# Neighbourhood attention's values computed with tokens on partitions, and a group's four items weighed in one run

## The chip, the cores and the metric

The kernel runs on one core of one Trainium2 chip. The metric is device time in microseconds of one execution. The five engines are TensorE (PE in the rows, its weight loads PEld), VectorE (DVE), ScalarE (ACT), GpSimd (POOL) and SyncE (SP, which here only issues DMAs).

## The reference

One trunk layer is applied to a prompt of 512 tokens and a sample of 1024, side by side 1536 tokens of 1024 features in fp32. Cut to what the change touches:

```python
n = _rmsnorm(h, attn_norm[i])
proj = n @ w_in[i]
qa, ka, va, qb, kb, vb = jnp.split(proj, splits, axis=-1)
out_a = _gqa_blocked(...)              # group A: 8 q heads, 2 kv heads
out_b = _neighbourhood_attention(qb.reshape(b, s, N_HEADS_B, HEAD_DIM), kb..., vb..., rpb_b[i])
mixed = jnp.concatenate([_rmsnorm(out_a, out_norm_a[i]), _rmsnorm(out_b, out_norm_b[i])], axis=-1)
h = h + mixed @ w_out[i]
...
# in _neighbourhood_attention, for each grid row of 64 tokens: 8 rows of keys, 16 columns around each query
sc = jnp.einsum('bqhd,bikhd->bhqik', q_row, k_strip) * scale + bias[None]
sc = jnp.where(col_ok[None, None, :, None, :], sc, -jnp.inf)
p = jax.nn.softmax(sc.reshape(b, h, GRID_W, kh * GRID_W), axis=-1)
return jnp.einsum('bhqik,bikhd->bqhd', p, v_strip)
```

The MLP, the layer's input embedding and the last norm follow. They are not touched.

## The kernel before

Features lie on partitions and tokens along the free axis. Every engine has its own program, written out by hand for each stage; semaphores join them, and nothing is reordered afterwards. So the order on an engine is the order in the source, and an engine that waits holds all that stands behind. An fp32 product is made of three fp32r ones (`three_pass`, L332 to L335): stationary operand and moving operand are each split into a high and a low part.

**Stage one** (0 to 340 us) is the input projection: 18 weight tiles of 128 output features, in nine bodies of two, weight slot 0 and slot 1. A tile is three groups of 512 tokens, each 8 blocks of features times three passes: 72 matmuls of 128x512, into PSUM banks 0 to 5. The weight of a later tile is loaded by SyncE (`load_weight`, L303, tile `raw`), scaled by the norm's gain on GpSimd (`scale_weight`, L310), and split into `WH` on ScalarE (`split_hi`, L325) and `WL` on VectorE (`split_lo`, L329). VectorE takes the results out of the banks and multiplies them by the tokens' reciprocal root mean square (`out_plain`, L803). For queries and keys of group B ScalarE writes the high part (L675) and VectorE the low one (L786); SyncE stores them to `heads` and `qkl`, and the value tiles, in full, to `qkv`. Group A's heads have their norm and rotation in between (`qsl`, L750, is read by TensorE in L566).

At the end of this stage SyncE's list has the last stores of heads and keys (L464, L466), group A's first loads (L962, L998), and only then the last two raw weights (L303).

**Group A** (340 to 573.5 us) is the grouped-query attention of the first half of the features.

**Group B** (573.5 to 713.3 us) has four pairs of heads. A pair has 24 items: two heads, three groups of 512 queries (256 keys wide for the first, 384 for the others), four columns. A block of keys, VROWS = 4 grid rows of 64 columns, is read through four overlapping windows of 32 columns. Items are run in steps, where TensorE does, at step m:

- the scores of item m+2 (L1216, L1217), into the banks 0 and 1;
- the turning of item m's probabilities (L1308), which ScalarE copies to `PF` (L1403);
- at odd m the weighing of two items with their values (`weigh_both`, L1332), 8 or 12 records;
- at m a multiple of 4 the reciprocal sums of the group before (`norm_row`, L1316), which ScalarE spreads (L1408);
- at some steps the turning of one block of values (`values_b`, L1199): four transposes from `vraw` into bank 3, copied to `VF` by ScalarE or VectorE.

VectorE adds the bias table and takes the row maximum (L1506), ScalarE takes the exponential (L1395). SyncE loads, for a pair, the bias tables (L1067), `vraw` (L998, one DMA of 768 KB), and queries and keys of head 0 and head 1 (L970, L958, with masks in the first pair, L993 and L994).

**Behind** (713.3 to 2060 us) come the output projection, the MLP and the input embedding.

The program below shows the functions that the change touches, with the profile's line numbers.

Of the kernel before, what the change touches and what calls it, by code (L numbers as in the profile page):

```python
# [27 lines left out]
P = 128  # L28
# [77 lines left out]
def build(nc, a):  # L106
    ctx = ExitStack()
    with ctx:
# [82 lines left out]
        qsh = nc.alloc_sbuf_tensor_at("qsh", [P, 2, GT], F32R, offset=c.at)  # L191
        accx = c("accx", [2, GT])
# [14 lines left out]
        PF = nc.alloc_sbuf_tensor_at("PF", [P, 2, 3, 2 * P], F32, offset=probs_home)  # L207
        VF = [nc.alloc_sbuf_tensor_at(f"VF{n}", [P, len(NA_LEFT), P], F32, offset=probs_home + (6 + 2 * n + 2 * (n > 2)) * KB) for n in range(VBLOCKS)]
# [154 lines left out]
        def rms_recip(dve, call, n):  # L363
            dve.wait_ge(st_std, call)
            nc.vector.reciprocal(tok_r[:, 0:n], tok_std[:, 0:n]).then_inc(st_r, 1)
# [11 lines left out]
        def rms_row(act, number, bank, dst):  # L377
# [14 lines left out]
        BODIES = N_IN // 2  # L392
        PART = {(i, slot): "vqk"[(row - NA_TILES) % 3]
                for i in range(BODIES) for slot, row in ((0, 2 * i), (1, NA_TILES + i if i < NA_TILES else 2 * i + 1))
                if slot or i >= NA_TILES}
        ROW = {(i, slot): (2 * i + slot if i >= NA_TILES else NA_TILES + i) for i, slot in PART}
# [6 lines left out]
        def stores_before(i, slot):  # L403

            return sum({"v": 16, "q": 64, "k": 80}[PART[x]] for x in PART if x[1] == slot and x[0] < i)
        g_ld, begun, k_hi, k_lo, mk_ld, mk_hi, mk_st = (sem(x) for x in ("g_ld", "begun", "k_hi", "k_lo", "mk_ld", "mk_hi", "mk_st"))
# [28 lines left out]
        POOLED = KT - 2  # L435

        def s1_sync(sp):
# [14 lines left out]
            def store_plain(i, slot):  # L452
# [4 lines left out]
                else:  # L457
# [3 lines left out]
                    n = (row - NA_TILES - 1) // 3 * 2 + is_key  # L461
# [10 lines left out]

            store_plain(0, 1)
            for i in range(1, BODIES):
                if i < BODIES - 1:
                    load_weight(sp, i * 2 + 2, 0)
                    load_weight(sp, i * 2 + 3, 1)
                if i >= NA_TILES:
                    store_plain(i, 0)
# [10 lines left out]
                if i == NA_TILES + 1:  # L490
# [8 lines left out]
                    load_values("A", 0)  # L499
# [36 lines left out]
        def s1_tensor(pe):  # L536
# [12 lines left out]
            def spread(g):  # L549
                rms_spread(pe, g + 1, 0, g + 1, ROWBANK, g if g else None)  # L550
# [49 lines left out]

            def body(i):
# [15 lines left out]
            with pe.Fori(NA_TILES + 1, BODIES) as i:  # L617
                for second in range(2):
                    for g in range(G):
                        main(i, g, second)  # L620

        def s1_scalar(act):
# [61 lines left out]

            def body(i):
# [2588 lines left out]
```

## Time and profile before

| | |
|---|---|
| median of three runs | 2060.61 us (2057.25 to 2061.07) |
| the profiled execution's own time | 2061.84 us |
| its span in the trace | 2060.1 us |
| TensorE busy over the span | 2006.7 us, 97% |
| VectorE, ScalarE, GpSimd | 1442.2, 837.9 and 489.6 us |
| mean granted clock of TensorE | 0.987 |

The busy share is a mean over stages with different limits. How to read the rows further down: a timeline row is start, duration, engine, source line, operation, result<-operands, shape, and in brackets the idle time before it with what released it. The ends of TensorE's matmuls are modelled, so an interval from start to start is the safer measure. The granted clock is a share of 2.4 GHz, the upper one of two levels; 1.2 GHz is the lower.

### The profile page before, as it was taken

To read this page: it belongs to the slowest core of one execution; us is meant where nothing else is said; L and a number is where in the kernel's file an instruction comes from. 1 tells how busy PE (TensorE), PEld (TensorE's weight loads), DVE (VectorE), ACT (ScalarE), POOL (GpSimd) and SP (SyncE) were. 2 spreads that over 40 slices of the span, in tenths; PEclk is the share of its full clock that TensorE was granted. 3 is DMA by queue.
4 is the path that set the end of the run, shared out by engine and by line. 5 is a ranking of instruction groups with operands and counts; after the bars stand their busy time and mean duration, and the time that the engine had idled before them with its cause. 6 is when DMAs were issued, how large, how long until landed. Compare 5 with 4: busy or idle time off the path is not lost.

```text
span 2060.1 us, 28702 instructions
## 1 busy us (share of the span) xinstructions
PE 2006.7 (97%) x9858; PEld 1603.2 (78%) x9858; DVE 1442.2 (70%) x1806; ACT 837.9 (41%) x1336; POOL 489.6 (24%) x339
## 2 busy tenths in 40 slices
PE   8999999999999999999999999999999999999996
PEld 6778887655667788788888888888888887887885
DVE  6799834888867866797656755665678876974546
ACT  6232212444467821354433443443345333354223
POOL 4113112767732133201211221122100000122101
PEclk9999999999999999999999999999999999999998
DMA  5152666521178342202222122222246433550003
GB/s 189 44 165 87 210 173 177 112 46 23 32 184 176 70 180 75 93 25 91 84 92 92 56 92 87 93 70 92 92 174 229 169 123 138 182 186 30 33 31 123
DMA packets 96729, 227.47 MB, mean 110 GB/s; under 512 B 26768, under 2 KB 27152, under 8 KB 96656
## 3 DMA queue, kind: packets, MB, share of 16 engines
q1 hardware_dynamic: 95792, 225.38, 35.4%
q10 hardware_dynamic: 864, 1.13, 0.2%
q8 instruction: 44, 0.72, 0.2%
q14 instruction: 29, 0.24, 0.0%
HBM read 156.75 MB, written 69.73 MB: 110 GB/s over the span
## 4 chain that ended last, share of the span: by engine, by line
PE 77%; DVE 9%; issue 6%; ACT 3%; DMA 2%; POOL 1%; SPq 1%; ACTq 0%; DVEq 0%; POOLq 0%
PE ps L333 22%; PE ps L334 22%; PE ps L335 22%; PE ps L1298 2%; DVE qstd L755 1%; PE ps L1244 1%; PE ps L1252 1%; DMA raw<-in_w 1%; DVE qt L768 1%; POOL key_sum L1154 1%; PE ps L1229 1%; PE ps L1332 1%; DMA KLB<-qkl 1%; PE ps L1308 1%; PE ps L1216 1%
## 5 line engine op out<-in xcount | busy, mean ns | idle before, releaser
L333 PE MATMUL ps<-NH,WH 128*128 128x512 f32 x840 | 336.6, 401 | 17.5 <-DVE WL L738 9.0
L334 PE MATMUL ps<-NL,WH 128*128 128x512 f32 x840 | 333.0, 396 | 0.0
L335 PE MATMUL ps<-NH,WL 128*128 128x512 f32 x840 | 333.0, 396 | 0.0
L333 PE MATMUL ps<-NH,AH 128*128 128x512 f32 x528 | 205.7, 390 | 0.0
L335 PE MATMUL ps<-NH,AL 128*128 128x512 f32 x528 | 205.6, 389 | 0.0
L334 PE MATMUL ps<-NL,AH 128*128 128x512 f32 x528 | 205.6, 389 | 0.0
L333 PEld LDWEIGHTS ps<-NH,WH 128*128 128x128 f32 x840 | 161.4, 192 | 55.8 <-DVE NL L732 8.7
L335 PEld LDWEIGHTS ps<-NH,WL 128*128 128x128 f32 x840 | 161.2, 192 | 34.5
L334 PEld LDWEIGHTS ps<-NL,WH 128*128 128x128 f32 x840 | 161.5, 192 | 32.8
L2274 POOL TENSOR_TENSOR S_raw<-A_raw 128x512 f32<-128x512 f32 x40 | 53.0, 1326 | 425.1 <-PE ps L335 377.7
L334 PE MATMUL ps<-ZS 128*128 128x512 f32 x300 | 116.8, 389 | 0.0
L335 PE MATMUL ps<-ZS 128*128 128x512 f32 x300 | 116.8, 389 | 0.0
L333 PE MATMUL ps<-ZS 128*128 128x512 f32 x300 | 116.8, 389 | 0.0
L333 PEld LDWEIGHTS ps<-NH,AH 128*128 128x128 f32 x528 | 99.2, 188 | 20.7 <-DVE AL L1799 0.2
L335 PEld LDWEIGHTS ps<-NH,AL 128*128 128x128 f32 x528 | 99.2, 188 | 20.6
L310 POOL TENSOR_TENSOR raw<-raw,gains 128x1024 f32<-128x1024 f32 x31 | 67.2, 2174 | 201.3 <-DMA raw<-in_w 201.3
L334 PEld LDWEIGHTS ps<-NL,AH 128*128 128x128 f32 x528 | 99.2, 188 | 20.4
L1497 DVE TENSOR_REDUCE nmax<-ps 128x1 f32<-128x1024 f32 (+1 forms) x96 | 97.0, 1041 | 25.1 <-PE ps L1229 24.6
L1154 POOL TENSOR_TENSOR key_sum<-key_sum,PT 128x512 f32<-128x512 f32 x80 | 110.9, 1386 | 7.6
L2677 DVE TENSOR_TENSOR u_a<-u_a,ps 128x512 f32<-128x512 f32 x40 | 27.3, 684 | 104.0 <-PE ps L335 104.0
L1415 ACT ACTIVATE PT<-ps 128x512 f32<-128x512 f32 x160 | 87.0, 595 | 31.1 <-PE ps L1252 30.9
L334 PE MATMUL ps<-HR,SH 128*128 128x512 f32 x240 | 93.4, 389 | 0.0
(295 smaller groups left out, 4489.2 us busy)
## 6 DMA issues: line engine op xcount, KB each, us to landing
raw<-in_w SPq DMA_DIRECT2D x58, 512.0 KB, 4.3
A_raw<-in_wu SPq DMA_DIRECT2D x84, 256.0 KB, 2.7
act<-ca SPq DMA_DIRECT2D x22, 768.0 KB, 3.3
RA<-in_w SPq DMA_DIRECT2D x12, 768.0 KB, 6.2
xst<-in_xT SPq DMA_DIRECT2D x24, 256.0 KB, 3.4
H<-in_xT SPq DMA_DIRECT2D x8, 768.0 KB, 8.7
RB<-act SPq DMA_DIRECT2D x8, 768.0 KB, 5.7
out_yT<-H SPq DMA_DIRECT2D x24, 256.0 KB, 2.1
```

What stands on the lines that cost most here:

```text
L310: nc.gpsimd.tensor_tensor(v, v, g, ALU.mult).then_inc(w_sc, 1)
L333: nc.tensor.matmul(out, wh, xh, start=first, stop=False, skip_group_check=onto)
L334: nc.tensor.matmul(out, wh, xl, start=False, stop=False, skip_group_check=onto)
L335: return nc.tensor.matmul(out, wl, xh, start=False, stop=last, skip_group_check=onto)
L755: nc.vector.reciprocal(qstd[:, g % 2, :], qstd[:, g % 2, :]).then_inc(q_rec, 1)
L768: nc.vector.tensor_tensor(qt[dst, 1, :], qn[src, g % 2, :], rope_s[src, tab], ALU.mult).then_inc(q_part, 1)
L1154: nc.gpsimd.tensor_tensor(acc, one, PT[:, b % 2, kb, :], ALU.add).then_inc(p_sum, 1)
L1298: nc.tensor.matmul(bank[cols(half, DH), 0:HALF_Q], VA[s][:, window("A", 4 * b)[0] // P + kb, :], PT[:, b % 2, kb, cols(half, HALF_Q)], sta ...
L1415: nc.scalar.activation(PT[:, b % 2, kb, :], ps[:, 4 + kb % 2, :], ACT.Exp, scale=-1.0).then_inc(a_exp, 1)
L1497: nc.vector.tensor_reduce(nmax[:, m:m + 1], score_bank(m, w), AXX, ALU.min).then_inc(m_done, 1)
L2274: nc.gpsimd.tensor_tensor(S_raw[:, x, :], one, two, op).then_inc(s_sum, 1)
L2677: nc.vector.tensor_tensor(out, one, ps[:, bank, :], ALU.add).then_inc(combo, 1)
```

## The change

Values of group B: the weight tiles are reordered so that the four value tiles are the last (14 to 17). They are no longer computed like the others. 24 token tiles follow the last other tile: for each of two weight pairs, 12 blocks of 128 tokens are the stationary operand and two value tiles, 256 columns, the moving one; 24 matmuls each. ScalarE takes a tile out of its bank with the tokens' factor as a scale (`value_scaled`), into one of six buffers, and SyncE stores it by two DMAs to `values`, where a token's features lie together. With value tiles gone from the earlier bodies, key and query tiles take their places there.

In group B the values are then loaded, block by block and window by window (`load_block`), as TensorE reads them, so `vraw`, the transposes and their copies go. Reciprocals and both weighings of a group stand in one run at every fourth step (`weigh_group`). Scores are made three items ahead (`LEAD`), in the banks 0, 1 and 3, and `PF` has four buffers.

```diff
+        def value_tile(x):                       # TensorE, stage one
+            i, t = divmod(x, TOKEN_TILES)
...
+            if x < VALUE_BUFS:
+                pe.wait_ge(b_ev if x >= G else a_ev, 3 * (VALUE_BODY - 1) + x % G + 1)
+            else:
+                pe.wait_ge(vt_out, x - VALUE_BUFS + 1)
+            wh, wl = value_weights(VALUE_BODY + i)
+            out = ps[:, x % VALUE_BUFS, 0:2 * P].rearrange("p (a n) -> p a n", a=2)
+            for k in range(KT):
+                mm = three_pass(out, NH[:, k, cols(t, P)], NL[:, k, cols(t, P)], wh[:, :, cols(k, P)], wl[:, :, cols(k, P)], k == 0, k == KT - 1)
...
-            with pe.Fori(NA_TILES + 1, BODIES) as i:
-                for second in range(2):
-                    for g in range(G):
-                        main(i, g, second)
+            for x in range(VALUES):
+                value_tile(x)
...
+        def value_scaled(x):                     # ScalarE, stage one
...
+            if x >= VALUE_BUFS and x % HALF_BUFS == 0:
+                values_stored(act, x // HALF_BUFS % 2, x // VALUE_BUFS)
...
+            nc.scalar.activation(value_out[:, x % VALUE_BUFS, :], ps[:, x % VALUE_BUFS, 0:2 * P], ACT.Copy, scale=tok_r[:, t:t + 1]).then_inc(vt_out, 1)
...
+            for x in range(VALUES):
+                value_scaled(x)
+                if x in (1, 3):
+                    value_hi(2 * VALUE_BODY + 2 + x // 2)
...
+            def store_values(x):                 # SyncE, stage one
+                sp.wait_ge(vt_out, x + 1)
+                for r in range(P // GRID):
...
+                    nc.sync.dma_start(dst, value_out[cols(r, GRID), x % VALUE_BUFS, :].rearrange("p (a n) -> p a n", a=2)).then_inc(vt_st[x // HALF_BUFS % 2], 16)
...
-            load_values("B", 0)                  # SyncE, first pair of group B
+            for n in range(3):
+                load_block(0, n)
             load_queries("B", 0, 0)
             load_keys("B", 0, 0)
...
+            sp.wait_ge(pv_done, NPAIR_A * 6 - 1)
+            load_block(0, 3)
+            load_block(0, 4)
             load_queries("B", 0, 1)
             load_keys("B", 0, 1)
             load_masks(1)
+            sp.wait_ge(pv_done, NPAIR_A * 6)
+            load_block(0, 5)
             with sp.Fori(1, NPAIR_B) as i:       # later pairs
                 load_table(i, 0)
-                load_values("B", i)
...
                     if s == 0:
                         load_table(i, 1)
+                        weighed(i, 4)
+                        load_block(i, 0)
+                        load_block(i, 1)
+                weighed(i, 5)
+                load_block(i, 2)
+                weighed(i, 6)
+                for n in range(3, VBLOCKS):
+                    load_block(i, n)
...
-                if m >= 3:                       # TensorE, group B
-                    weigh_step(kind, p, m, before)
-                if m % 4 == 0 and m:
-                    norm_row(kind, p, m // 4 - 1)
-                if i is not None:
-                    new_values(kind, p, m, after, values_b)
+                if m % 4 == 1 and m > 4:
+                    weigh_group(p, m // 4 - 1)
+                elif m == 1 and before == "B":
+                    weigh_group(p - 1, 5)
```

On ScalarE, the end of stage one before: the splits of the last weights (L325) and the high parts of the last heads' tiles (L675) up to the load of group A's table.

```order
L325 ACTIVATE WH<-raw 128x1024 [waits w_done,w_sc] x2
L675 ACTIVATE obh<-ob 128x512 [waits b_ev,st_b]
L675 ACTIVATE obh<-ob 128x512 [waits b_ev] x2
L325 ACTIVATE WH<-raw 128x1024 [waits w_done,w_sc]
L675 ACTIVATE oah<-oa 128x512 [waits a_ev,st_a]
L675 ACTIVATE oah<-oa 128x512 [waits a_ev] x2
L726 ACT_TABLE_LOAD
```

The same place now; `VWH` is the high part of the first two value weights, `value_out` a buffer of evacuated values, L729 the old L675 and `WH` the last two weights.

```order
L746 ACTIVATE VWH<-raw 128x1024 [waits q_fin,w_sc]
L729 ACTIVATE obh<-ob 128x512 [waits b_ev,st_b]
L729 ACTIVATE obh<-ob 128x512 [waits b_ev] x2
L755 ACTIVATE value_out<-ps,tok_r 128x256 [waits vt_rdy,st_r]
L755 ACTIVATE value_out<-ps,tok_r 128x256 [waits vt_rdy]
L746 ACTIVATE WH<-raw 128x1024 [waits w_done,w_sc]
L755 ACTIVATE value_out<-ps,tok_r 128x256 [waits vt_rdy] x2
L746 ACTIVATE WH<-raw 128x1024 [waits w_done,w_sc]
```

The last two weights' splits stand behind the second and the fourth evacuation.

On SyncE at the same place the list before, from the last heads' stores on, with group A's tiles of keys, queries and values (`KHA`, `QA`, `vraw`):

```order
L464 DMA heads<-obh 64x1536 x4
L466 DMA qkl<-obl 128x1536
L962 DMA QA_98<-qkh 32x1536 x2
...
L998 DMA vraw<-qkv 128x1536
L303 DMA raw<-in_w 128x1024 x2
L456 DMA qkv<-oa 128x1536
```

And now:

```order
L488 DMA heads<-obh 64x1536 x4
L490 DMA qkl<-obl 128x1536
L1057 DMA QA_101<-qkh 32x1536 x2
...
L1092 DMA vraw<-qkv 128x1536
L305 DMA raw<-in_w 128x1024 x2
L503 DMA values<-value_out 64x2x128 x48
```

The last raw weights keep their place behind group A's loads; the 48 stores of values follow them.

On TensorE in group B before, two neighbouring steps, from one item's scores on (`KHB`, `QB` the operands of scores, `PR` probabilities, `PF` turned ones, `VF` value blocks):

```order
L1316 MATMUL ps<-ident,rinv 64x128 [waits o_done]
L1316 MATMUL ps<-ident,rinv 64x128 x3
L1347 REGISTER_ALU
L1216 MATMUL ps<-KHB_103,QB_101 128x384 [waits m_done]
L1217 MATMUL ps<-KLB_105,Q_0_132 128x384
L1308 MATMUL ps<-ident,PR 128x128 [waits t_free1,e_done]
L1308 MATMUL ps<-ident,PR 128x128 x2
L1332 MATMUL ps<-PF,VF_111 64x128 [waits t_free1,t_free0]
L1332 MATMUL ps<-PF,VF_111 64x128
L1332 MATMUL ps<-PF,VF_112 64x128 x2
L1195 ISA
L1199 MATMUL ps<-ident,vraw 128x128 [waits v_free]
```

And now, one step that holds a group's run:

```order
L1407 MATMUL ps<-ident,PR 128x128 x2
L1413 REGISTER_ALU [waits ri_ok]
L1415 MATMUL ps<-ident,rinv 64x128 [waits o_done]
L1415 MATMUL ps<-ident,rinv 64x128 x3
L1425 ISA [waits t_free1,t_free0]
L1431 MATMUL ps<-PF,VF_116 64x128 [waits o_done,g_ld]
L1431 MATMUL ps<-PF,VF_116 64x128
L1431 MATMUL ps<-PF,VF_117 64x128 x2
L1431 MATMUL ps<-PF,VF_118 64x128 x2
L1431 MATMUL ps<-PF,VF_116 64x128 [waits t_free1,t_free0]
```

Reciprocals and weighing were spread over separate steps, with a value block's transposes in some; now they follow each other, and the value transposes are gone.

## Rows read from the trace of the kernel before

**Rows 1.** Windows: us, PE, PEld, DVE, ACT, POOL, clock, DMA, GB/s; group B.
```profile
573.50:713.30 139.80, 134.70 (x1269) 105.10 (x1265) 105.68 (x328) 100.37 (x291) 32.41 (x23) 1.00 0.70 157
```
**Rows 2.** Timeline of TensorE in group B, items of 384 keys.
```profile
598.33 0.44 PE L1216 MATMUL ps<-KH,Q 128*128 128x384 f32 x1
...
599.20 0.66 PE L1316 MATMUL ps<-ident,rinv 128*64 128x128 f32 x8
599.79 0.44 PE L1216 MATMUL ps<-KH,Q 128*128 128x384 f32 x1
...
601.24 0.44 PE L1216 MATMUL ps<-KH,Q 128*128 128x384 f32 x1
...
601.95 0.42 PE L1216 MATMUL ps<-KH,Q 128*128 128x384 f32 x1
...
602.79 0.88 PE L1332 MATMUL ps<-PF,VF 128*64 128x128 f32 x12
603.60 0.44 PE L1216 MATMUL ps<-KH,Q 128*128 128x384 f32 x1
```
**Rows 3.** Timeline of TensorE, first and last matmul of stage one's last tiles.
```profile
307.05 0.49 PE L333 MATMUL ps<-NH,WH 128*128 128x512 f32 x1 [0.35 <-DVE WL L329]
...
339.59 0.39 PE L335 MATMUL ps<-NH,WL 128*128 128x512 f32 x1
```
**Rows 4.** Timeline of SyncE's queue at the end of stage one.
```profile
276.58 4.31 SPq L464 DMA_DIRECT2D heads<-obh  x4
...
291.67 0.90 SPq L303 DMA_DIRECT2D raw<-in_w  x2
```
**Rows 5.** DMA issues, 255 to 306 us: count, KB each, median us to landing.
```profile
raw<-in_w SPq DMA_DIRECT2D x2, 512.0 KB, 10.7
```
**Rows 6.** Timelines of GpSimd and of ScalarE, the last two weights.
```profile
302.07 3.76 POOL L310 TENSOR_TENSOR raw<-raw,gains 128x1024 f32<-128x1024 f32 x2 [41.52 <-DMA raw<-in_w]
...
304.00 1.06 ACT L325 ACTIVATE WH<-raw 128x1024 fp32r<-128x1024 f32 x1 [27.22 <-POOL raw L310]
```
**Rows 7.** Timeline of TensorE in group B, products of 256 columns.
```profile
592.15 0.37 PE L1216 MATMUL ps<-KH,Q 128*128 128x256 f32 x1
592.36 0.28 PE L1217 MATMUL ps<-KL,Q 128*128 128x256 f32 x1
592.48 0.38 PE L1308 MATMUL ps<-ident,PR 128*128 128x128 f32 x2
```
**Rows 8.** Timeline of VectorE in stage one, one low half.
```profile
207.13 0.69 DVE L786 SCALAR_TENSOR_TENSOR obl<-ob,obh 128x512 fp32r<-128x512 f32 x1
```
**Rows 9.** Timelines of VectorE and TensorE, `qsl` and its reader.
```profile
176.01 0.68 DVE L750 TENSOR_TENSOR qsl<-qsq,qsh 128x512 fp32r<-128x512 f32 x1
...
177.99 0.39 PE L566 MATMUL ps<-qsh,blk_r 128*128 128x512 f32 x1
```
**Rows 10.** Groups by line and form, ScalarE, group B: busy, mean ns, idle before.
```profile
L1408 ACT ACTIVATE rspread<-ps 128x256 f32<-128x256 f32 x24 | 8.8, 368 | 0.4 <-PE ps L1316 0.4
```
**Rows 11.** Windows, columns as in rows 1, just behind group B.
```profile
728.50:734.00 5.50, 5.50 (x15) 4.36 (x16) 0.30 (x1) 0.28 (x1) 0.00 (x0) 0.53 1.02 421
```
**Rows 12.** Waits of TensorE in group B: us in total, times, longest.
```profile
PE ps L1216 <- DMA KLB<-qkl: 2.5, 2, 2.2
PE ps L1199 <- ACT VF L1390: 2.2, 8, 0.3
```
**Rows 13.** Timeline of TensorE, one value block's transposes.
```profile
645.03 0.66 PE L1199 MATMUL ps<-ident,vraw 128*128 128x128 f32 x4
645.45 0.37 PE L1216 MATMUL ps<-KHB,QB 128*128 128x256 f32 x1
```
**Rows 14.** Timeline of SyncE's queue, the last mask of the first pair.
```profile
574.35 0.60 SPq L994 DMA_DIRECT2D KL<-na_mask_r  x1
```
**Rows 15.** DMA issues, columns as in rows 5: 571 to 587, and 620 to 645.
```profile
KL<-na_mask_r SPq DMA_DIRECT2D x1, 384.0 KB, 11.9
...
KL<-qkl SPq DMA_DIRECT2D x1, 384.0 KB, 12.1
```

More of the change, by code:

```diff
@@ L477, in s1_sync @@
                     load_weight(sp, i * 2 + 3, 1)
+                if i >= VALUE_BODY:
+                    for x in range(TOKEN_TILES):
+                        store_values((i - VALUE_BODY) * TOKEN_TILES + x)
+                    continue
                 if i >= NA_TILES:
@@ L616, in s1_tensor @@
             body(NA_TILES)
-            with pe.Fori(NA_TILES + 1, BODIES) as i:
-                for second in range(2):
-                    for g in range(G):
-                        main(i, g, second)
+            for second in range(2):
+                for g in range(G):
+                    main(VALUE_BODY - 1, g, second)
+            for x in range(VALUES):
+                value_tile(x)
         def s1_scalar(act):
@@ L1025, in read_out @@
             return None
[L1027 removed]
+        FIRST_ORDER = [4, 0, 1, 2, 3, 5, 6, 7]
         oh_hi, oh_lo = sem("oh_hi"), sem("oh_lo")
         LAP = 4
[L1031 to L1039 removed]
         def every_pair(eng, step):
@@ L1125, in s2_pool @@
                 pool.wait_ge(zeroed, n)
+                if n == 5:
+                    for half in range(2):
+                        values_stored(pool, half, VALUES // VALUE_BUFS)
                 nc.gpsimd.memset(v, value).then_inc(zeroed, 1)
@@ L1445, in step @@
                     ahead_hi(m == 17)
-                new_values(kind, p, m, after, values_b, (0, 2, 4))
-                if m % 4 == 0 and m:
+                if m % 4 == 1 and m > 4:
                     spread_copy(p, m // 4 - 1)
-                if m == 0 and before == "B":
+                if m == 1 and before == "B":
                     spread_copy(p - 1, 5)
@@ L1588, in step @@
                     out("B", *over)
+                if after is None and m == 18:
+                    dve.wait_ge(oh_hi, 1)
+                    k = FIRST_ORDER[0]
+                    nc.vector.tensor_tensor(NL[:, k, cols(0)], H[:, k, cols(0)], NH[:, k, cols(0)].bitcast(F32),
+                                        ALU.subtract).then_inc(oh_lo, 1)
                 if before == "A" and m == 0:
@@ L3210, in layout @@
     head = [q[ROTARY] for q in head]
-    plain = [640 + k] + [768 + 512 * part + P * i + k for i in range(4) for part in range(3)]
+    plain = [640 + k] + [768 + 512 * part + P * i + k for i in range(4) for part in range(2)] + [1792 + P * i + k for i in range(4)]
     order = [y for two in zip(head, plain[:NA_TILES]) for y in two] + plain[NA_TILES:]
```

210 lines of the change are left out of this document (118 added, 92 removed).

## The prediction

> **What bounds the kernel now.** I read the page's rows by stage first, then TensorE's own timeline where the change works, then the queue of SyncE and the waits there.
>
> Group B, the stretch from 573.5 to 713.3 us, has TensorE busy for 134.70 of 139.80 us at a full granted clock, while VectorE has 105.68 and ScalarE 100.37 [rows 1]. So group B is bound by TensorE's string of small matmuls, about 35 us for each of four head pairs. DMA is next: a share of 0.70 of 139.80 is 97.9 us, 24.5 us per pair. In its timeline an item of 384 keys without any excursion takes 0.71 us (601.24 to 601.95); one with the reciprocals' row (L1316) behind it 1.46 (598.33 to 599.79); one with the short run of weighing (L1332) 1.45 (599.79 to 601.24), and with the long one of twelve records 1.65 (601.95 to 603.60) [rows 2].
>
> The end of stage one is TensorE too. Its last projection tile runs from 307.05 to 339.59 without a gap, 143 intervals of 0.228 us, and ends at 339.98 [rows 3]. The weights of this tile arrive just in time: the wait before 307.05 is 0.35 us [rows 3], the raw block is issued at 291.67 behind other issues of SyncE [rows 4], lands 10.7 us later [rows 5], and GpSimd starts on it at 302.07 [rows 6]. That just-in-time row is where I look hardest, since the change puts new work behind it.
>
> **Stage one, part by part.** The four value tiles move to the end and are computed as 24 token tiles of 24 matmuls with 256 columns, 576 in place of 288 with 512.
>
> *The matmuls.* The trace has 256-column products in group B: 592.36 to 592.48 is 0.12 us where the next load is hidden, 592.15 to 592.36 is 0.21 where it is not [rows 7]. Half of 0.228 is 0.114. The bounds are 0.114 and 0.21; I take 0.12, the case in which product follows product. A token tile is then 24 x 0.12 = 2.88 us, all 24 are 69.1 us, against 288 x 0.228 = 65.7 before: +3.4.
>
> The Trainium skill ("TensorE: Matmul & The Clock Gate", section "LDWEIGHTS (loading the stationary operand)") puts a load at the stationary block's columns over 1.2 GHz, 107 ns for 128 columns; its "Back-to-back issue gap" has 256 columns at 109 ns. By it load and product just balance, and the 576 would be 62.8 us, an estimate; the row's 0.12 is above it. The rule also speaks against the change: with half the columns there is no slack left under which a load could hide.
>
> *Where they begin.* Without its wait of 0.35 the last body would have begun at 306.70, so the body before began 144 x 0.228 = 32.8 earlier, at 273.9. Three more low halves now stand on VectorE in an earlier body, since a key tile takes a value tile's place there: 3 x 0.69 = 2.1 us [rows 8]. VectorE's qsl is done at 176.69 and TensorE reaches its reader at 177.99 [rows 9], so 1.3 of the 2.1 is hidden; I carry +0.9. The value tiles begin at 274.8.
>
> *The stall.* The change's order on ScalarE puts the high half of weight 16 behind the second token tile's evacuation, and all later evacuations behind it. TensorE has six banks, so tile 8 needs the third evacuation. Weight 16's raw block is still loaded at the end of SyncE's list, behind the heads' stores from 276.58 and group A's loads, issued at 291.67 [rows 4]. By the same list it comes 0.9 later for the shift, and 1.8 for stores that now fall later: landed and taken up at 302.07 + 2.7 = 304.8. Scaling is half of 3.76, 1.9; the high half 1.06 [rows 6]; the third evacuation about 0.4, as ScalarE's 128x256 from the banks takes 368 ns [rows 10]. Tile 8 starts at about 308.2. TensorE has done eight tiles by 274.8 + 23.0 = 297.8: a stall of 10.4 us. What hides a late weight now, a whole body of 32.8 us, is gone: the evacuation itself waits.
>
> *The rest.* Sixteen tiles are 46.1 us, and after a pause of this size the granted clock is low: after the end of group B it was 0.53 of the full 2.4 GHz, so the lower level of 1.2, for 5.5 us [rows 11], which costs half of some 5 us, 2.5. Before the fall TensorE had waited. The last tile ends at 308.2 + 46.1 + 2.5 = 356.8, against 339.98: **+16.8 us**. Group A waits for these evacuations as it waited for the old ones. The new wait of every third evacuation, from the seventh on, is for stores issued three to six tiles before, at least 8.6 us; behind it on ScalarE stand only evacuations, and I charge nothing: the raw block, eight times a store's 64 KB, landed in 10.7 [rows 5]. The bounds: +11 if the raw block's wait is half as long and the products go at 0.114, +21 if the stores of 48 x 64 KB hold the evacuations as well.
>
> **Group B, part by part.**
>
> *Three excursions become one.* Eight records, of L1316, take 0.66 us and twelve, of L1332, 0.88 [rows 2]: (0.88 - 0.66) / 4 = 0.055 each. Twelve are 0.66, so the fixed part of that excursion is 1.65 - 0.71 - 0.66 = 0.28; the reciprocals' eight are 0.44, which leaves 0.31. A group pays three such parts now and one after: 0.57 to 0.6 saved, times 24 groups, at least 13.6 us. The lower bound is nothing, if the fixed part is a wait for VectorE or ScalarE and returns elsewhere; the waits of TensorE in this stage name only 2.2 us for ScalarE [rows 12], so I take the 13.6.
>
> *Value transposes go.* One block of four costs 645.03 to 645.45, 0.42 us [rows 13]; 24 blocks are 10.1. Their copies on ScalarE and VectorE go too, off the path.
>
> *A DMA wait goes.* Two waits for KLB, 2.5 us [rows 12], came from the loads of a new pair standing in one burst; the change spreads these. 13.6 + 10.1 + 2.5 = 26.2.
>
> *What is late next.* Three score banks and four buffers give ScalarE and VectorE a longer lead, yet with TensorE at 27 to 28 us per pair they have 26.4 and 25.1 by [rows 1], less the copies. I charge 0.1 us per group, 2.4 in all, for moments in which one of them is last.
>
> *Values by DMA.* The blocks overlap, so a pair now reads 1.57 MB in pieces of 512 B instead of 0.79. At 157 GB/s over 139.80 us and 97.9 us of activity, DMA moved 224 GB/s while active; 0.79 MB more are 3.5 us per pair, 28.0 in all, as long as TensorE's new pair. The row that bears on the first pair is the masks: issued at 574.35, landed 11.9 us later at 586.2 [rows 14, 15]. The change puts two value blocks (0.52 MB, 2.3 us at 224 GB/s) ahead of this set, whose last is then there at 588.5. With three banks TensorE reads it at step 9: nine steps of 28 / 24 = 1.17 us behind 573.5, with some 1 us for group A's last sums among them, put that at 585.1. A stall of 3.4. In later pairs the last value blocks are issued behind the second head's keys, and KL there took 12.1 us [rows 15]; against the about 13 us between issue and use I charge 1.3 a pair, 3.9 in three, with bounds of 0 and 5 a pair. SyncE's new wait for a pair's last weighing ends at step 1 of the next pair; queued behind it stand that pair's last value blocks and the table of the pair after, which has over 20 steps left, so I charge nothing for the table.
>
> 26.2 - 2.4 - 3.4 - 3.9 = **-16.5 us**, between -25 and -10.
>
> **Sum.** 16.8 - 16.5 = +0.3. The profiled execution took 2061.84, 1.2 above the median of 2060.61; the forecast is 2062.1 by the profiled one and 2060.9 by the median. I forecast 2061. About 0.2%, 4 us, is what a measurement here can tell from no change.
>
> **Rivals.**
>
> *DMA holds group B (slower).* If the value rows, queued behind the keys, end last in each of the three later pairs, TensorE's group run stands for 5 us there in place of 1.3: 11 us of the gain return, group B gives 5.4, and the time is 2061 + 11 = 2072. For it: DMA at 28.0 us a pair and 12.1 us landings [rows 1, 15]. Against: vraw, as large, landed ahead of use every time, no wait for it in [rows 12]. It decides from 1.3 + (4.1 - 0.3) / 3 = 2.6 us a pair. Chance 0.25.
>
> *Weight loads show (slower).* At 0.21 per product [rows 7] 576 take 121.0 us, 55.3 more than the 65.7 before. Eight tiles then take 40.3, so the stall of 10.4 and its clock are gone: 55.3 + 0.9 - 16.5 = +40, about 2100. Against: 0.21 stands where the stationary block changes beside a wait for other engines. Chance 0.05.
>
> *The weight is in time, or B has no DMA wait (faster).* If the raw block is issued as early as SyncE can, say 7 us earlier, the stall is 3 and the clock stays: 2061 - 7.4 - 2.5 = 2051; if group B keeps 23.8 of 26.2, losing only the 2.4, it is 2061 - 7.3 = 2054. I join both to one case, 2053. Against the first: SyncE's rows at 276.58 to 291.67, which the change leaves in their order. Chance 0.34.
>
> **How the numbers follow.** The forecast has 0.36. Its own range is 2055 to 2068. The whole range takes in the faster case and the DMA case: 2048 to 2075; outside lie the loads that show and a double gain, together under 0.2. Faster by over 0.2% 0.34, within it 0.36, slower 0.30.
>
> **What would show it.** In the profile after: TensorE's gap of about 10 us between the eighth and ninth token tiles, released by ScalarE's evacuation, and a lower granted clock behind it; an interval near 0.12 in the tiles; stage one ending near 357. In group B a stage of about 123 us, TensorE's run of reciprocals and weighing as one, and two or three waits of 1 to 3 us for VF or KL. The prediction is wrong if the gap is absent, if the interval is near 0.2, or if group B waits for VF by more than 2.6 us in every later pair.

## The result and the profile after

The changed kernel takes 2074.89 us (five runs, 2067.01 to 2077.62), the kernel before 2057.25 us in the same comparison. The ratio is 1.0073, 95% interval 1.0057 to 1.0089: slower by 0.7%, some 15 us. I had forecast no change at 2061. In a second comparison the unaltered changed kernel gave 2076.63 against 2059.57, ratio 1.0076 (1.0059 to 1.0092).

The executions of the changed kernel spread more than those of before. Its first profile is of an execution of 2067.01, its fastest; a second one is of 2080.99. Both are read below, since together they show what is constant and what is not.

```
                           before   first profile   second profile
end of stage one           339.98       354.67          359.41
end of group A             575.64       588.87          593.67
end of group B             713.34       718.90          731.63
length of group B          137.70       130.03          137.96
own time                  2061.84      2067.01         2080.99
```

The table is from the starts and ends of TensorE's rows. Against before, stage one is 14.7 and 19.4 us longer; group A some 1.4 us shorter in both; group B 7.7 us shorter in the one, 0.3 longer in the other; what follows is within 1 us.

The end of stage one in TensorE's timeline, first profile: the ninth token tile, and the last matmul.

```profile
306.71 0.58 PE L335 MATMUL ps<-VWH,NH 128*128 128x256 f32 x1 [9.00 <-ACT value_out L755]
...
354.39 0.28 PE L337 MATMUL ps<-WH,NL 128*128 128x256 f32 x1
```

ScalarE's timeline just ahead of it, and evacuations some tiles later:

```profile
305.23 1.06 ACT L746 ACTIVATE WH<-raw 128x1024 fp32r<-128x1024 f32 x1 [24.29 <-POOL raw L312]
306.20 0.82 ACT L755 ACTIVATE value_out<-ps,tok_r 128x256 f32<-128x256 f32 x2
...
314.39 0.47 ACT L755 ACTIVATE value_out<-ps,tok_r 128x256 f32<-128x256 f32 x1 [2.40 <-PE ps L337]
317.27 0.47 ACT L755 ACTIVATE value_out<-ps,tok_r 128x256 f32<-128x256 f32 x1 [2.40 <-PE ps L337]
```

These answer to [rows 3, 6]. ScalarE stands 24.29 us for the last raw weights with the evacuations behind it, and TensorE 9.00 us for the third evacuation. From 314.39 to 317.27 a tile takes 2.88 us, 24 matmuls of 0.120.

The stall's clock, windows as in [rows 1]:

```profile
305.00:310.00 5.00, 3.29 (x15) 3.30 (x16) 3.04 (x2) 4.06 (x8) 3.43 (x3) 0.50 0.22 43
310.00:315.00 5.00, 5.00 (x42) 5.00 (x41) 0.00 (x0) 1.30 (x3) 0.00 (x0) 0.96 0.54 102
```

TensorE, having stood for 9 us, goes on at the lower level, 0.50, and is back at 0.96 in the next window. Sixteen tiles take 306.71 to 354.51, one interval behind the last start: 47.8 us for 46.1, so the clock costs 1.7.

Group B in the same windows, first profile, then the second with two stretches of its first pair in which the granted clock is low:

```profile
588.90:718.90 130.00, 114.96 (x1151) 94.13 (x1151) 98.35 (x313) 91.71 (x277) 30.80 (x21) 0.99 0.88 192
```

```profile
593.70:731.60 137.90, 118.68 (x1151) 97.53 (x1151) 98.22 (x313) 91.88 (x277) 30.76 (x21) 0.95 0.83 180
602.10:605.50 3.40, 3.40 (x26) 2.97 (x23) 2.13 (x7) 1.33 (x5) 2.66 (x2) 0.51 1.06 211
609.00:615.80 6.80, 4.64 (x37) 4.32 (x37) 0.90 (x3) 1.09 (x3) 1.78 (x1) 0.50 0.68 176
```

TensorE is no longer busy all the time: 114.96 of 130, where [rows 1] had 134.70 of 139.80. The DMA share is up from 0.70 to 0.88. In the second profile the granted clock falls to the lower level twice in the first pair. The first fall, at 602.1, comes behind waits for VectorE's row maximum (1.4 us) and ScalarE; the first profile has it too, from 597.2 to 600.6. The second, at 609.0, lies inside the wait of 3.8 us for the masks (607.34 to 611.16) and lasts 6.8 us.

What TensorE waits for in group B, first profile:

```profile
PE ps L1407 <- ACT PR L1480: 8.4, 23, 1.5
PE ps L1315 <- DMA KLB<-qkl: 1.7, 2, 1.6
PE ps L1315 <- DVE nmax L1585: 1.4, 1, 1.4
PE ps L1431 <- DMA VF<-values: 1.3, 1, 1.3
...
PE ps L1315 <- DMA KL<-na_mask_r: 0.6, 1, 0.6
```

And the second:

```profile
PE ps L1407 <- ACT PR L1480: 8.4, 24, 1.5
PE ps L1315 <- DMA KL<-na_mask_r: 3.8, 1, 3.8
PE ps L1315 <- DMA KLB<-qkl: 3.1, 2, 2.0
PE ps L1315 <- DVE nmax L1585: 1.4, 1, 1.4
PE ps L1431 <- DMA VF<-values: 0.9, 1, 0.9
```

Of [rows 12] the wait for KLB has stayed, and 8.4 us of waits for ScalarE's exponentials are new in both.

The second useful reading is the pace. These are the lengths of group B's groups of four items, from the starts of ScalarE's exponentials in each trace, six to a pair (the last group has no successor):

```
                   pair 1                    pair 2                    pair 3                    pair 4
before             7.4 7.3  5.6 5.0 4.8 7.5 | 6.0 6.6 5.7 5.0 4.9 5.7 | 6.0 6.6 5.7 5.0 4.9 5.4 | 6.0 6.4 5.8 5.2 5.5
after, first       6.5 8.8  5.8 4.7 4.9 5.4 | 4.7 4.9 6.8 4.7 4.9 5.2 | 4.7 4.9 5.3 4.7 4.9 6.8 | 4.7 4.9 5.9 5.5 5.0
after, second      6.5 8.7 11.3 4.7 4.9 5.0 | 4.7 4.9 6.4 4.7 4.9 6.3 | 4.7 4.9 5.3 4.7 4.9 7.3 | 4.7 4.9 6.1 5.5 5.0
weighing apart     6.5 6.5 12.0 5.0 5.1 5.3 | 4.9 5.1 5.6 4.8 5.1 5.3 | 4.9 5.1 7.7 4.8 5.1 5.3 | 4.9 5.1 6.5 4.9 5.4
few bytes          6.5 8.8  6.1 4.7 4.9 5.0 | 4.7 4.9 5.3 4.7 4.9 5.0 | 4.7 4.9 5.3 4.7 4.9 5.0 | 4.7 4.9 5.9 5.5 5.0
few, third buffer  5.9 6.8  4.7 5.4 5.1 5.1 | 4.7 5.2 4.4 4.7 5.1 5.1 | 4.7 5.2 4.4 4.7 5.1 5.1 | 4.7 5.1 5.4 5.1 5.3
```

The last three rows are of experiments below. The undisturbed groups repeat to 0.1 us; what differs from one execution to the next is a few groups in which TensorE waits for DMA.

### The profile page after: what moved, and what is told of

Read it like the earlier page. It is cut to its first block, busy times and chain, and to the rows that moved or that the text cites. A ratio compares the mean times of both kernels' runs of the same rounds, so it can differ in the third digit from the quotient of the medians.

```text
span 2065.2 us, 29171 instructions
## 1 busy us (share of the span) xinstructions
PE 1990.7 (96%) x10050; PEld 1606.3 (78%) x10050; DVE 1423.0 (69%) x1782; ACT 840.3 (41%) x1348; POOL 490.3 (24%) x339
## 4 chain that ended last, share of the span: by engine, by line
PE 71%; DVE 10%; issue 9%; DMA 3%; POOL 3%; ACT 3%; SPq 1%; POOLq 0%; ACTq 0%; DVEq 0%
PE ps L335 22%; PE ps L336 22%; PE ps L337 22%; POOL key_sum L1263 2%; DVE qstd L835 1%; DMA KLB<-qkl 1%; DVE qt L848 1%; PE ps L1431 1%; DMA raw<-in_w 1%; PE ps L1397 1%; PE ps L1343 1%; DVE ob L883 1%; PE ps L1407 1%; DVE H L3113 0%; ACT PR L1480 0%
## 5 line engine op out<-in xcount | busy, mean ns | idle before, releaser
L335 PE MATMUL ps<-NH,WH 128*128 128x512 f32 x744 | 298.7, 401 | 17.1 <-DVE WL L818 9.0
L336 PE MATMUL ps<-NL,WH 128*128 128x512 f32 x744 | 295.0, 396 | 0.0
L337 PE MATMUL ps<-NH,WL 128*128 128x512 f32 x744 | 294.6, 396 | 0.0
L335 PEld LDWEIGHTS ps<-NH,WH 128*128 128x128 f32 x744 | 143.0, 192 | 51.0 <-DVE NL L812 8.9
L337 PEld LDWEIGHTS ps<-NH,WL 128*128 128x128 f32 x744 | 142.9, 192 | 30.7
L336 PEld LDWEIGHTS ps<-NL,WH 128*128 128x128 f32 x744 | 143.3, 193 | 29.0
```

Of the source, the lines that this page charges most:

```text
L335: nc.tensor.matmul(out, wh, xh, start=first, stop=False, skip_group_check=onto)
L336: nc.tensor.matmul(out, wh, xl, start=False, stop=False, skip_group_check=onto)
L337: return nc.tensor.matmul(out, wl, xh, start=False, stop=last, skip_group_check=onto)
```

## The experiments

Every edit is on the changed kernel, if not said otherwise.

**The changed kernel again.**

> The changed kernel once more, unaltered, for a second profile. Its five runs lay from 2067.01 to 2077.62 us and the profiled one was the fastest, so its trace shows +5 us, not the +17 of the median. If the spread is of the DMA in group B, a slower profile has a longer group B (130.0 us in the first trace) with waits of TensorE for VF, KLB or KL beyond the 3.6 us there. If it is of stage one, the stall ahead of the ninth token tile is longer than 9.0 us. If it is spread over the later stages, both stages are as in the first trace and the time behind 718.8 us is longer than 1335 us.

Ratio 1.0076. This is the second profile above. Both places moved: the masks' wait in group B, and stage one, where the value tiles begin at 279.07, some 4.6 us later than in the first profile, ahead of the same stall of 9.0. TensorE's and VectorE's rows of this kernel show from where:

```profile
179.72 0.80 PE L602 MATMUL ps<-qsh,blk_r 128*128 128x512 f32 x1 [3.27 <-DVE qsl L830]
```

```profile
177.84 1.23 DVE L331 TENSOR_TENSOR WL<-raw,WH 128x1024 fp32r<-128x1024 f32 x1 [1.63 <-ACT WH L327]
```

In [rows 9] TensorE came later than `qsl` here and did not wait at all. Now it waits 3.27 us, as VectorE waited 1.63 for ScalarE; in the first profile it waited 2.02. In the second the granted clock is low behind the wait, and in the first it is 1.00 in the same stretch:

```profile
178.90:185.70 6.80, 5.98 (x14) 4.72 (x15) 5.42 (x5) 2.71 (x5) 0.00 (x0) 0.50 1.02 235
```

The size of the wait goes with the clock some 36 us earlier. Eight of the thirteen profiles of the changed kernel and its variants have the lower level for 3.4 us from about 141 us on (139 to 143), behind a wait of 2.0 to 2.5 us there; in five that wait is 1.7 to 1.8 and the clock does not fall. In the eight the wait near 178 is 3.3 to 3.4 us, in the five 1.7 to 2.2, or 1.9 and 0.4 where the masks' copy stands aside as below. Why the wait near 141 differs stays open.

**The late weight earlier.** The two raw weights are loaded ahead of the last heads' stores and group A's loads.

```diff
-                if i < BODIES - 1:
+                if i < VALUE_BODY:
                     load_weight(sp, i * 2 + 2, 0)
                     load_weight(sp, i * 2 + 3, 1)
...
+                if i == VALUE_BODY - 1:
+                    load_weight(sp, i * 2 + 4, 0)
+                    load_weight(sp, i * 2 + 5, 1)
                 store_plain(i, 1)
```

> The last two raw value weights are loaded ahead of the last heads' stores and of group A's loads, right after the first half's stores of the last body; nothing else changes. Theory of the late weight: the stall of 9.0 us ahead of the ninth token tile and the low clock behind it (about 2.5 us) go, so 11 us faster than the changed kernel, about equal to before. Rival, that the stall is of ScalarE's or the stores' making: it stays, and the time is the same within 2 us.

2065.99 us, ratio 1.0027 (1.0015 to 1.004): 10.6 us less than the 2076.63 of the changed kernel in the same comparison. The stall is gone: ScalarE's evacuations run on at the tiles' own pace, as this row at the place of the old stall shows.

```profile
298.46 0.47 ACT L758 ACTIVATE value_out<-ps,tok_r 128x256 f32<-128x256 f32 x1 [2.41 <-PE ps L337]
```

So the late weight was the larger part of the loss: 10.6 us for the 9.0 and 1.7 of the trace, somewhat under its price in the sum (10.4 and 2.5).

**Fewer bytes of values.** In the later pairs 16 of 128 partitions are loaded.

```diff
+                if not isinstance(i, int):
+                    src = bass.AP(tensor=a["values_tensor"], offset=i * (T * P) + at * P, ap=[[P, 16], ...])
+                    nc.sync.dma_start(VF[n][0:16, 2 * half:2 * half + 2, :], src).then_inc(vf_ld[VALUES_OF[n]], 16)
+                    continue
                 nc.sync.dma_start(VF[n][:, 2 * half:2 * half + 2, :], src).then_inc(vf_ld[VALUES_OF[n]], 16)
```

> In the later three pairs only 16 of 128 partitions of each value block are loaded, so an eighth of the bytes by as many DMAs (the outputs of those heads are not the reference's); the first pair is whole. If DMA holds group B (values queued behind keys, keys behind values), 4 to 10 us faster than the changed kernel, and the spread of its runs falls. If group B is held by the exchange between TensorE, ScalarE and VectorE, within 1.5 us of it.

2079.62 us, ratio 1.0102 (1.0082 to 1.0122): not faster. Group B is 134.1 us long, between the 130.0 and 138.0 of the two profiles; it still waits for the masks and for KLB, and not for VF:

```profile
PE ps L1411 <- ACT PR L1484: 8.4, 23, 1.5
PE ps L1319 <- DMA KL<-na_mask_r: 3.5, 1, 3.5
PE ps L1319 <- DMA KLB<-qkl: 3.2, 1, 3.2
```

My first rival, value rows that queue behind the keys and end last, falls with this: an eighth of the values' bytes gave nothing back. The keys and their masks are what is late.

**Weighing apart.**

```diff
-                if m % 4 == 1 and m > 4:
-                    weigh_group(p, m // 4 - 1)
+                if m % 4 == 3:
+                    weigh_both(p, m // 4, m - 3)
+                if m % 4 == 0 and m:
+                    norm_row("B", p, m // 4 - 1)
+                if m % 4 == 1 and m > 4:
+                    weigh_both(p, m // 4 - 1, m - 3).then_inc(pv_done, 1)
...
```

> The reciprocals and the two weighings of a group stand again in three separate steps, as before the change; values, banks and buffers stay as changed. By my sum, with 0.57 us for two fixed parts in each of 24 groups, 13.6 us slower than the changed kernel. If the run of 24 records itself makes TensorE late for ScalarE and VectorE, so that most of the saving is lost in waits, less than 5 us slower or even faster.

2078.77 us, ratio 1.0097 (1.0078 to 1.0116): 2 us slower than the changed kernel in the medians, which the intervals do not tell from no change, and not 13.6. TensorE's waits in it, and a stretch without any of them:

```profile
PE ps L1315 <- DMA KL<-na_mask_r: 4.8, 1, 4.8
PE ps L1431 <- DMA VF<-values: 2.6, 2, 2.4
PE ps L1407 <- ACT PR L1486: 1.4, 3, 0.7
```

```profile
645.80:655.50 9.70, 9.70 (x95) 7.65 (x92) 7.34 (x24) 7.45 (x23) 1.28 (x1) 1.00 1.21 218
```

Apart, TensorE is busy all 9.70 us of this stretch, and its waits for ScalarE are 1.4 in the whole stage. In one run they are 8.4. In the table an undisturbed pair apart is 4.9 + 5.1 + 5.6 + 4.8 + 5.1 + 5.3 = 30.8 us, in one run 29.5. That is 0.22 per group, 5.2 us in 24, of my 0.57; less if DMA has a part in the 5.6. And in the first pair the run loses: its second group takes 6.5 us apart and 8.8 in one run, where TensorE waits 1.43 us for VectorE's row maximum and the clock falls behind it; apart there is neither.

**The masks' copy aside.** On ScalarE in stage one, body 3.

```diff
+                if i == 3:
+                    act.wait_ge(mk_ld, 16)
+                    nc.scalar.activation(mask_r[:], mask_in[:], ACT.Copy).then_inc(mk_hi, 1)
                 if i <= NA_TILES:
                     high_head(i - 1)
...
                 high_plain(i, 1)
-                if i == 3:
-                    act.wait_ge(mk_ld, 16)
-                    nc.scalar.activation(mask_r[:], mask_in[:], ACT.Copy).then_inc(mk_hi, 1)
```

> In body 3 ScalarE's copy of the masks (1.47 us) moves from behind the three new high halves into ScalarE's idle time ahead of them; nothing else changes. The changed kernel waits 2.0 to 3.4 us for qsl near 176 us, where the kernel before did not, and the granted clock falls behind it in some runs. Theory that this wait comes by ScalarE (three high halves, the masks, then the next weight's high half, for which VectorE waits 1.63): the wait near 176 shrinks by about 1.4 and the kernel gains 1.5 to 4 us. Theory of the forecast, that only VectorE's three low halves count: no change of the wait, and the same time within 1 us.

The wait for `qsl` goes from 3.27 to 1.92, by 1.35:

```profile
179.93 0.50 PE L602 MATMUL ps<-qsh,blk_r 128*128 128x512 f32 x1 [1.92 <-DVE qsl L830]
```

Both profiles are of those with the low clock near 141 us. In the profiles without it the wait is 1.7 to 2.2 us with the copy in its old place and 0.4 with it aside, again some 1.4 less. The time, 2075.01 against 2076.63 with a ratio of 1.0084 (1.0065 to 1.0104) for 1.0076, doesn't tell this small gain. The rows show the path: a part of it is ScalarE's.

**Keys first.**

```diff
-            sp.wait_ge(pv_done, NPAIR_A * 6 - 1)
-            load_block(0, 3)
-            load_block(0, 4)
             load_queries("B", 0, 1)
             load_keys("B", 0, 1)
             load_masks(1)
+            sp.wait_ge(pv_done, NPAIR_A * 6 - 1)
+            load_block(0, 3)
+            load_block(0, 4)
```

> In the first pair of group B the second head's queries, keys and masks are issued ahead of the value blocks 3 and 4, without their wait for group A's weighing. Theory that these blocks and that wait make the masks late (wait of 3.5 to 4.8 us and low clock behind it, group 3 of the pair 10.4 to 12.0 us long in place of 5): the masks' wait goes to under 1, and the kernel gains 3 to 6 us. Rival, that DMA is simply full there: the stall moves to VF 3 and 4 and under 1.5 us is gained.

2071.59 us, ratio 1.0069 (1.0045 to 1.0093); 5 us less in the medians, and not clear of the intervals. In the trace no wait for the masks is left among the first rows (it is 0.4 us), and the pair's third group takes 6.3 us in place of 11.3. One trace would not show this, since the first profile had 0.6 without the edit. But of seven profiles with the old order five have a wait of 3.4 to 4.8 us for the masks, and of six with the new one none has more than 1.5.

```profile
PE ps L1407 <- ACT PR L1480: 8.5, 24, 1.5
PE ps L1315 <- DMA KLB<-qkl: 2.3, 2, 1.6
PE ps L1315 <- DVE nmax L1585: 1.4, 1, 1.4
```

**The three repairs together.**

> The early weight, the masks aside and the keys first together. If the three costs are separate, they add: 11 + 2 + 4 = 17 us off the changed kernel's 2076, 2059, which is the time of before within 3 us. If group B's DMA takes back what starts earlier, 2064 or more.

2061.77 us (twelve runs), ratio 1.0013 (0.9998 to 1.0028): 13 to 15 us of the loss are gone, and the kernel is where before is. The repairs add, nearly. Group B's window in its profile, in which the waits for VF (3.9 us), KLB (1.4) and KL (0.4) are 5.7 us together:

```profile
579.40:711.70 132.30, 114.98 (x1153) 93.92 (x1151) 98.35 (x313) 91.72 (x277) 30.83 (x21) 0.99 0.87 184
```

**One copy more on VectorE, at two places.** First at items 0, 4, 8 and so on:

```diff
...
-                    if m % 2 == 1:
+                    if m % 2 == 1 or m % 4 == 0:
                         turned(kind, p, m)
```

> Each group's first copy of turned probabilities goes from ScalarE to VectorE: VectorE has 0.55 us more in each of 24 groups, ScalarE 0.49 less, TensorE the same. If VectorE is now the floor of group B (4.72 us of work in a group of 4.7 to 4.9 us), the undisturbed groups go to about 5.3 and group B is 10 to 13 us longer. If TensorE's own issue is still the floor, the groups stay at 4.7 to 4.9 and the time is within 3 us; if ScalarE, the groups get shorter.

2074.84 us; the undisturbed groups stay at 4.7 and 4.9. So VectorE's amount of work is not the floor. Then, on top of the three repairs, at items 2, 6, 10 (`m % 4 == 2`), where the chain behind the long run begins:

> As the three repairs together, and the copy of turned probabilities that stands first after a group's run (items 2, 6, 10 and so on) goes from ScalarE to VectorE. Moving the other even copy changed no group. Theory of the exchange: after the run of 24 records ScalarE has TensorE's turned item, its copy and the next exponential in one chain, and TensorE's third turning waits 0.35 us for that, 8.3 us in 23 places; without the copy the chain is 0.4 shorter, the waits fall to under 2 us and the undisturbed groups from 4.7 and 4.9 to about 4.4 and 4.6, group B some 6 us shorter than with the three repairs. Rival, that the whole loop is bound by VectorE: groups get longer, as it has 0.55 more.

2080.19 us, ratio 1.0102 (1.008 to 1.0124), groups of 5.7 to 6.3 in the last three pairs: my expectation missed. The wait for ScalarE did fall, and a longer one came in its place:

```profile
PE ps L1318 <- DVE nmax L1588: 20.4, 22, 2.5
PE ps L1410 <- ACT PR L1483: 3.4, 4, 2.4
```

VectorE has about as much to do as in the run before, 108.7 us in the stage for 104.5. But its copy now waits for the turning behind TensorE's run (1.56 us at 640.53), and the group's output, the reciprocal and the next row maximum, which starts at 641.98, stand behind that copy. Place decides here, not amount.

**A third buffer of probabilities.** On top of the three repairs; the exponential can then stand ahead of the copy.

```diff
-            return PR[:, m % 2, 0:w]
+            return PR[:, m % 3, 0:w] if m % 3 < 2 else osum[:, 0:w]
...
-                if m % 2 == 0:
+                if m % 4 == 0:
                     turned(kind, p, m, 0)
-                else:
+                elif m % 2:
...
+                if m % 4 == 2:
+                    turned(kind, p, m, 0)
```

> As the three repairs together, with a third buffer of probabilities; so at the same items ScalarE's exponential can stand ahead of the copy, in the time in which TensorE runs reciprocals and weighing. No work moves between engines. Theory of the exchange: as above, the waits of TensorE for the exponentials fall from 8.3 to under 2 us, groups near 4.4, 6 to 8 us shorter than with the three repairs, about 2055, unless DMA (28 us of activity a pair) takes the place; then waits for KLB or VF grow by as much.

2061.69 us, ratio 1.0012 (0.9996 to 1.0028). The buffer is the tile `osum`. The waits for ScalarE fall from 8.3 to 3.0 us, and all but nothing is gained (group B 131.4 us for 132.3): the 6 to 8 us that I expected did not come.

```profile
PE ps L1318 <- DMA KLB<-qkl: 4.2, 2, 2.5
PE ps L1410 <- ACT PR L1483: 2.3, 3, 1.6
PE ps L1318 <- DVE nmax L1590: 2.0, 2, 1.8
PE ps L1434 <- DMA VF<-values: 1.7, 2, 1.3
PE ps L1318 <- DMA KL<-na_mask_r: 1.5, 1, 1.5
...
PE ps L1410 <- ACT osum L1483: 0.7, 2, 0.5
```

**Few bytes, without and with the third buffer.** On top of the repairs, and of the third buffer. The query and key loads of the later pairs are cut as the values' were.

```diff
-            nc.sync.dma_start(dst, src).then_inc(done, 16)
+            rows = dst.shape[0] if isinstance(i, int) else 16
...
+            nc.sync.dma_start(dst[0:rows], src).then_inc(done, 16)
```

> The three repairs together, and in the later three pairs of group B only 16 partitions of every query, key and value load (as many DMAs, an eighth to a quarter of the bytes; the outputs of those heads are not the reference's). This shows group B without DMA. Theory that DMA takes much of the gain: group B falls from 132 us by the 5.7 us of waits for VF, KLB and KL and by the spread of the runs. Theory of the exchange: the undisturbed groups stay at 4.7, 4.9 and 5.1 to 5.3, and TensorE still waits some 8.3 us for ScalarE; group B is about 126 us.

> The same few bytes with the third buffer of probabilities and ScalarE's exponential ahead of the copy. If the third buffer's gain was taken back by DMA (waits of 8.1 us in place of 5.7), it shows here: group B 5 to 6 us shorter than with few bytes alone, about 120, near my sum of 121 us (137.7 less 16.5). If it was taken back by the loop itself, the two differ by under 2 us.

Ratios 0.9994 (0.9983 to 1.0005) and 0.9982 (0.9968 to 0.9996). Group B's windows, without and with the third buffer:

```profile
577.90:704.40 126.50, 114.35 (x1151) 94.01 (x1151) 98.35 (x313) 91.53 (x277) 30.75 (x21) 0.99 0.34 67
```

```profile
575.40:700.10 124.70, 116.28 (x1153) 95.07 (x1152) 97.46 (x314) 92.47 (x278) 30.82 (x21) 0.99 0.34 67
```

So DMA costs the repaired kernel 132.3 - 126.5 = 5.8 us of group B, the 5.7 of its waits. And without DMA the third buffer is worth 1.8, so the loop of the three engines took that gain back, not DMA alone. The listed waits do not show how: the one for VectorE's row maximum grows from 1.4 us to this,

```profile
PE ps L1327 <- DVE nmax L1599: 3.4, 5, 1.8
```

but 2.8 of it stands in the first pair. In the undisturbed pairs 2 and 3 the waits are short and fall under the matmuls' modelled ends; the starts show them. Without the third buffer 14 turnings in these two pairs start late behind their scores, by 5.5 us in all against the 0.12 (256 columns) and 0.18 us (384) of the others. With it 12 do, by 2.8 us, and now 12 scores start late behind a turning, by 2.4 us in all against the 0.03 of the others. One of these:

```profile
607.10 0.39 PE L1419 MATMUL ps<-ident,PR 128*128 128x128 f32 x2
607.45 0.44 PE L1327 MATMUL ps<-KHB,QB 128*128 128x384 f32 x1
```

VectorE's pass over the scores three items before, whose bank these need, ends at 607.39. So half of the lateness before turnings went, nearly as much came back before scores, and a pair goes from 29.5 to 29.2 us.

No version that computes the whole is faster than before.

## Why the prediction missed, step by step

**The sum.** I had 16.8 - 16.5 = +0.3, and 2061. The measured 2074.89 lies outside my own range, 2055 to 2068, and inside the whole one, 2048 to 2075, by 0.1 us. That is luck: the second comparison gave 2076.63, and in the first the kernel before took 2057.25 in place of the 2060.61 that I added to. As a change, some +15 us by the ratio (12 to 18 by its interval) stands at the +14 at which the whole range ends. Against the two profiles it is 14.7 and 19.4 for stage one, and -7.7 and +0.3 for group B. Stage one was sized rightly, as a whole. The step that failed is group B's gain, -16.5 between -25 and -10: above all the charge of 2.4 us for moments in which ScalarE or VectorE is last, where TensorE waits 8.4 us for ScalarE alone, and the assumption that all four pairs gain alike.

**Stage one.** The interval was taken at 0.12 [rows 7] and is 0.120. The Trainium skill ("TensorE: Matmul & The Clock Gate", section "Back-to-back issue gap") gives 262 cycles for 256 columns at 2.4 GHz, an estimate of 109 ns. The measured tile decides, and its 24 matmuls are 10% slower than that. The stall came out at 9.0 for 10.4, by the mechanism named, and the removal experiment confirms it. The clock behind it cost 1.7 for 2.5.

The shift by the moved key tiles was mis-sized: +0.9 forecast (2.1 - 1.3 is 0.8), 0.6 in the first profile and 5.2 in the second. I had counted VectorE's three low halves and left out ScalarE's three high halves. They put the masks' copy, and behind it the next weight's high half, on the path to `qsl`. That is a moved step of which I priced one engine's instructions only. Its size differs between executions with the granted clock: in the second profile the lower level from 178.9 to 185.7 us follows the longer wait.

**Three excursions in one.** Forecast 13.6, less 2.4 for moments in which another engine is last: 11.2. Measured by the weighing apart: 5.2 by the undisturbed pairs, less than 3 with the first pair's loss of 2.3, and 2.1 by the medians. The fixed parts did go. In one run 8 + 16 records take this, in the first profile of the changed kernel:

```profile
644.28 0.42 PE L1315 MATMUL ps<-KH,Q 128*128 128x384 f32 x1
...
645.18 0.66 PE L1415 MATMUL ps<-ident,rinv 128*64 128x128 f32 x8
645.67 1.04 PE L1431 MATMUL ps<-PF,VF 128*64 128x128 f32 x16
646.64 0.44 PE L1315 MATMUL ps<-KH,Q 128*128 128x384 f32 x1
```

From scores to scores that is 2.36 us; less 0.71 for an item without any excursion [rows 2] and 24 records at 0.055, 1.32, one fixed part of 0.33 stays where three had cost 0.28 to 0.31 each. This is about the 0.57 to 0.6 a group that I had forecast. But a run of this length keeps TensorE from turning, ScalarE stands for a turned item, and TensorE's third turning afterwards stands for ScalarE:

```profile
642.87 0.39 ACT L1488 ACTIVATE PF<-ps 128x256 f32<-128x256 f32 x1 [1.61 <-PE ps L1407]
643.15 0.61 ACT L1480 ACTIVATE PR<-SC,nmax 128x384 f32<-128x384 f32 x1
```

```profile
643.42 0.34 PE L1316 MATMUL ps<-KL,Q 128*128 128x384 f32 x1
643.98 0.54 PE L1407 MATMUL ps<-ident,PR 128*128 128x128 f32 x3 [0.22 <-ACT PR L1480]
```

ScalarE idles 1.61, then copies, then starts the exponential that TensorE needs. In 23 or 24 places the waits are 8.4 us where I charged 2.4. I had compared amounts of work per pair, 26.4 and 25.1 us for two engines against 27 to 28, and not the chain copy, exponential, turning.

**Value transposes.** Forecast 10.1. Weighing apart against before, an undisturbed pair goes from 33.9 (pair 2) to 30.8: 3.1, or 12.4 over four. The step is borne out, though not alone: the third bank of scores and the four buffers, which ScalarE and VectorE were to use, are in this difference too.

**Where pairs are whole.** I multiplied by four pairs. Without DMA, few bytes against before, pairs 2 and 3 gain 4.4 and 4.1. Pair 1 gains only 1.6: in its second group VectorE, which has group A's last outputs to do as well and is busy 7.8 of the 8.0 us to 596.0 in the first profile, is late with a row maximum by 1.4 us, and the granted clock is at the lower level for 3.4 us behind it. The group takes 8.8 us; in the two runs in which this fall came later, the late weight's and the fewer value bytes', it took 7.2. The last pair gains 2.9, with 1.8 lost around the pairs, which I put down to the run of the last group behind the last item. That is 11.2 for the stage (137.7 to 126.5), where 26.2 - 2.4 = 23.8 would have been left without DMA.

**DMA.** Credited 2.5 for the wait for KLB: not gone, 1.7 and 3.1. Charged 3.4 for the masks: 0.6 and 3.8, and in the second profile the granted clock falls to the lower level in this wait, for 6.8 us, which I had not charged here though I did in stage one; the group is 5.2 longer than with the few bytes. Charged 3.9 for values behind keys: 1.3 and 0.9, and their bytes don't matter. A faster loop leaves the keys less time to land; that this alone makes them late is not shown.

**The rivals.** The time came nearest to the first rival's 2072, for a reason that is only in part its own: DMA does hold group B, by keys and masks, and the larger loss is in stage one, where I had put it in my own sum. The rival of loads that show at 0.21 per matmul is refuted by 0.120. The faster one needed the weight in time and put 2051 on that; with it in time the kernel took 2065.99, and came level only with all three repairs. Of the signs by which I would have called the prediction wrong none appeared, though its group B was wrong: I had looked there for a wait for VF alone.

**Left open.** What the last 3 us between 124.7 and the 121 that I had summed consist of: the late starts of 2.6 us a pair in pairs 2 and 3 are known, the first pair and the stage's end are not divided. Why the masks are late in some executions and not in others, and why TensorE's wait near 141 us differs.

## What to carry to other kernels

When work is gathered into one long run on an engine, count the chain of the other engines across that run, item by item; their sums of work did not show it here. When a step is moved, list what it issues on every engine, and what stands behind each of these. And before new work is put behind a transfer that arrives just in time, move the issue of that transfer first: two lines in the queue's order were worth 10 us here.

## What the runs showed of the hardware

A DMA share of 0.87 hid nearly all of its time: 0.87 of 132.3 us are 115 us of activity, and cutting the keys', queries' and values' bytes so far that the share fell to 0.34 shortened group B by 5.8 us only. Such a share may bring spread: twelve runs of the repaired kernel lay from 2054.38 to 2070.85, ten with the few bytes from 2050.37 to 2059.36, and in the traces of the versions other groups were late each time.

After 9.0 us without work TensorE's granted clock was 0.50 in the window to 310 us and 0.96 in the next, and cost 1.7 us. In the first pair of group B it fell behind shorter waits too: behind one of 1.4 and one of 0.5 us, with 0.6 us of work between, it was at the lower level for 3.4 us in both profiles, and it fell again inside a wait of 3.8 us in the second.
